# Stage joins and tile order in a three-part encoder layer: columns, key loads and the last normalisation moved; attention tiles in another order

**Profiler page.** How to read it: one execution, slowest core, us unless ns; L and a number is a source line. 1 busy time by engine, 2 the same in 40 slices (tenths; PEclk the granted TensorE clock), 3 DMA queues, 4 the chain that set the end, 5 groups by cost and what they waited for, 6 DMA issues and landing times.

```text
span 2610.1 us, 41658 instructions; the slowest of 8 cores (2584.1 to 2610.1 us)
## 1 busy us (share of the span) xinstructions
PE 1999.1 (77%) x12864; PEld 996.8 (38%) x13091; DVE 994.0 (38%) x1856; ACT 928.2 (36%) x1571; POOL 903.0 (35%) x1498
## 2 busy tenths in 40 slices
PE   1999999874788888136777787878745199999997
PEld 1545444432344444002233334533322045544443
DVE  0212431122344444237666664155432132253224
ACT  1221421111244444136666664366543031141111
POOL 1001441124355566235543333134452201053015
PEclk9999999987899999556667666576656599999998
DMA  9577558774777785721011025701011547534402
GB/s 168 95 116 117 123 117 145 115 170 128 164 184 171 180 175 115 149 54 34 27 35 43 29 58 117 143 31 37 27 45 61 132 90 124 101 117 98 80 17 97
DMA packets 215076, 262.91 MB, mean 101 GB/s; under 512 B 119871, under 2 KB 148292, under 8 KB 213582
## 3 DMA queue, kind: packets, MB, share of 16 engines
q0 software_dynamic: 54896, 112.75, 27.9%
q1 hardware_dynamic: 159966, 147.48, 19.0%
HBM read 302.65 MB, written 76.56 MB: 145 GB/s over the span
## 4 chain that ended last, share of the span: by engine, by line
PE 51%; issue 11%; POOL 10%; DVE 9%; DMA 8%; ACT 6%; SPq 4%; DVEq 0%; POOLq 0%; ACTq 0%
PE p_pA L611 12%; PE p_pB L617 12%; PE p_pY L663 7%; PE p_Gb L878 6%; PE p_P L1583 3%; DMA s_XR<-xin 2%; PE p_P L1521 2%; DMA s_BIG<-w_condP 2%; PE p_P L1519 2%; POOL s_XO L370 1%; PE p_Yc L1459 1%; ACT s_E L1609 1%; ACT s_JA L1602 1%; POOL s_Tc L1801 1%; POOL s_T L368 1%
## 5 line engine op out<-in xcount | busy, mean ns | idle before, releaser
L611 PE MATMUL p_pA<-s_BIG 128*128 128x512 bf16 (+1 forms) x1710 | 360.2, 351 | 21.7 <-ACT s_S L457 7.5
L617 PE MATMUL p_pB<-s_BIG 128*128 128x512 bf16 (+1 forms) x1732 | 358.8, 348 | 1.5
L663 PE MATMUL p_pY<-s_WD,s_H 128*128 128x512 bf16 x1464 | 325.6, 381 | 19.8 <-DVE s_T L540 14.8
L526 DVE TENSOR_TENSOR s_H<-s_S,p_pB 128x512 bf16<-128x512 f32 (+1 forms) x220 | 133.4, 608 | 532.9 <-PE p_pB L617 523.0
L457 ACT ACTIVATE s_S<-p_pA 128x512 f32<-128x512 f32 (+1 forms) x220 | 117.2, 534 | 524.0 <-PE p_pA L611 524.0
L1679 DVE TENSOR_SCALAR_CACHE_REDUCE s_JD<-s_I,s_BS 128x256 bf16<-128x256 f32 (+14 forms) x270 | 235.9, 874 | 167.4 <-POOL s_BS L1773 157.9
L1602 ACT ACTIVATE s_JA<-s_I,s_BS 128x256 bf16<-128x256 f32 (+14 forms) x270 | 222.1, 822 | 160.4 <-POOL s_BS L1773 92.2
L1609 ACT ACTIVATE s_E<-p_P 128x1024 bf16<-128x1024 f32 x153 | 155.8, 1018 | 234.8 <-PE p_P L1521 161.9
L611 PEld LDWEIGHTS p_pA<-s_BIG 128*128 128x128 bf16 x1760 | 158.7, 99 | 184.9 <-issue 28.8
L617 PEld LDWEIGHTS p_pB<-s_BIG 128*128 128x128 bf16 x1760 | 160.1, 98 | 168.8 <-issue 4.9
L663 PEld LDWEIGHTS p_pY<-s_WD,s_H 128*128 128x128 bf16 x1496 | 145.7, 98 | 193.3 <-issue 23.2
(11 more groups left out here) (199 smaller groups left out, 2773.2 us busy)
## 6 DMA issues: line engine op xcount, KB each, us to landing
s_BIG<-f1gu POOLq DMA_DIRECT2D x44, 512.0 KB, 8.4
s_BIG<-f2gu POOLq DMA_DIRECT2D x44, 512.0 KB, 6.1
s_BIG<-w_condP POOLq DMA_DIRECT2D x36, 512.0 KB, 10.5
ct_scratch<-s_PO SPq DMA_DIRECT2D x40, 256.0 KB, 3.5
s_XR<-xin SPq DMA_DIRECT2D x17, 512.0 KB, 8.3
xs_scratch<-s_XO SPq DMA_DIRECT2D x17, 512.0 KB, 3.9
s_TAB<-k_rtab SPq DMA_DIRECT2D x17, 512.0 KB, 6.9
s_XRc<-xs_scratch SPq DMA_DIRECT2D x17, 512.0 KB, 4.0
```

Of the source, the lines that this page charges most:

```text
L526: e.tensor_tensor(out=H[:, st[2], s0:s0 + sn], in0=S[m % 2][:, 0:sn], in1=pB[m % 2][:, 0:sn], op=ALU.mult).then_inc(*hit(s + "_h", m))
L611: ins = e.matmul(pA[m % 2][:, 0:sn], lhsT=w[:, 0, kc, :], rhs=xmT[:, kc, s0:s0 + sn], start=(kc == 0), stop=(kc == 7))
L617: ins = e.matmul(pB[m % 2][:, 0:sn], lhsT=w[:, 1, kc, :], rhs=xmT[:, kc, s0:s0 + sn], start=(kc == 0), stop=(kc == 7))
L663: ins = e.matmul(pY[half][:, :], lhsT=H[:, f, l0:l0 + 128], rhs=WD[:, f, half * 512:(half + 1) * 512], start=(f == 0), stop=(f == NFC - 1))
```

**Timings so far.**

| what | value |
|---|---|
| time, median of 3 | 2602.86 us (2597.04 to 2604.36) |
| the profiled execution: its own time | 2611.38 us |
| its span | 2610.1 us |
| granted TensorE clock, slowest core, mean | 0.831 |
| TensorE busy | 1999.1 us (77%) |
| VectorE, ScalarE, GpSimd busy | 994.0, 928.2, 903.0 us (38, 36, 35%) |
| FFN 1, from the start to its fence | about 0 to 634 us |
| projection and retention | about 634 to 1068 us |
| attention | about 1068 to 2057 us |
| FFN 2 | from about 2057 us |

**Reference program.**

```python
x <- LN(ALPHA*x + 0.5*(1+g1)*SwiGLU1(mod1(x)))                      # FFN 1
x <- LN(ALPHA*x + (1+g2)*W_out[ retention | sparse attention ](mod2(x)))
x <- LN(ALPHA*x + 0.5*(1+g3)*SwiGLU2(mod3(x)))                      # FFN 2

def dsa_attend(q, iq, iw, qpos, k, v, ik, topk):        # topk = 256
    s = einsum('bqhd,bsd->bqhs', iq, ik) * IDX_DH**-0.5
    index_score = einsum('bqh,bqhs->bqs', iw, relu(s))
    index_score = where(key < limit(qpos), index_score, NEG)
    idx = top_k(index_score, topk)
    return softmax_attention(q, k[idx], v[idx])
```

**Patch.** At the joint of FFN 1 and projection, the first two normalised tiles are loaded and the scale and shift columns worked out before the fence. At the joint of projection and attention, only the keys and values of two tiles are loaded ahead of the rest, the others just ahead of the tile that needs them. At the joint of attention and FFN 2, the normalisation buffers stay in place across the joint, and the last tile's normalisation is issued behind it; FFN 2 loads its column constants first and takes its tiles in the order of `TILES`. `TILES` itself alternates large and small tiles.

```diff
-TILES = [1, 3, 5, 7, 9, 11, 13, 15, 16, 14, 12, 10, 8, 6, 4, 2, 0]
+TILES = [1, 8, 3, 10, 5, 12, 7, 14, 16, 6, 15, 4, 13, 11, 2, 9, 0]
```

Joint of FFN 1 and projection:

```diff
+def normalised(c, e, t):
+    e.dma_start(out=c.NBI[t % 2][:], in_=c.NS[t * 128:(t + 1) * 128, :]).then_inc(*c.tk.hit("b_nb%d" % (t % 2), t, 16))
...
@@ ffn_stage, sp
+                    if t == 12 and which == 1:
+                        for j in range(2):
+                            e.wait_ge(*at(s + "_ns%d" % j, j))
+                            normalised(c, e, j)
...
@@ ffn_stage, dve, after the last conditioning columns
+                    if st[1] == 5:
+                        e.wait_ge(*own(s + "_mod"))
+                        e.wait_ge(*at("u_lc", 0))
+                        input_columns(e, c.XG[:], c.XH[:], c.LC, 3, s + "_modc")
...
@@ second_stage, sp
             load(e, 0)
-            for i, (dst, src) in enumerate(((LC, "lnc1"), (GC, "gc"), (CMASK, "cmask"), (ACOS, "acos"), (ASIN, "asin"))):
+            load(e, 1)
+            for i, (dst, src) in enumerate(((GC, "gc"), (CMASK, "cmask"), (ACOS, "acos"), (ASIN, "asin"))):
                 e.dma_start(out=dst[:], in_=A[src]).then_inc(*hit("b_cn", i, 16))
             for b in range(4):
                 e.dma_start(out=S0[b][:], in_=A["sret"][b].rearrange("h k v -> k h v")).then_inc(*hit("b_s0", b, 16))
-            load(e, 1)
...
@@ second_stage, dve
-            e.wait_ge(*at("b_cn", 4))
-            e.tensor_tensor(out=XG[:], in0=c.MODT[:, 32:40, :], in1=lg, op=ALU.mult).then_inc(*hit("b_c0"))
-            e.tensor_tensor(out=XH[:], in0=c.MODT[:, 32:40, :], in1=lb, op=ALU.mult).then_inc(*hit("b_c0"))
```

Joint of projection and attention:

```diff
@@ third_stage, sp
-            for t in range(NT):
-                e.dma_start(out=KT[:, t, :, :].rearrange("p a b -> p (a b)"), in_=c.ATS[t][:, 512:1024]).then_inc(*hit("c_kt%d" % (t // 4), t, 16))
-                e.wait_ge(*at("c_one", 0))
-                e.dma_start(out=V[:, t, :, 0:64], in_=c.VTS[t].rearrange("p (h d) -> p h d", d=64)).then_inc(*hit("c_kt%d" % (t // 4), ("v", t), 16))
-                if t == 3:
-                    gate_rows(c, e, GB, 0, "c_gb")
...
+            kv = [0]
+            keys(e, kv, 2)
+            gate_rows(c, e, GB, 0, "c_gb")
...
                     if r + 2 < NT:
                         iload(e, r + 2)
+                    keys(e, kv, (TILES[r] | 1) + 1 if st[1] < 16 else 16)
+                    if st[1] == 16:
+                        keys1(e, 16)
```

Joint of attention and FFN 2:

```diff
@@ third_stage
-            store(e, NT - 1)
+            c.tail_sp = lambda e: store(e, NT - 1)
-            normalise(e, NT - 1)
+            c.tail_act = lambda e: normalise(e, NT - 1)
+            c.tail_pool = last_tile
+        def last_tile(e):
+            constants(e, NT - 1)
             affine(e, NT - 1)
-        fence(c)
+        fence(c, keep=("c_res", "c_n1", "c_var", "c_root", "c_rs", "c_n", "c_nb", "c_p", "c_x", "c_ns0", "c_ns1", "c_xs0", "c_xs1"))
...
@@ ffn_stage, sp
             if which == 2:
+                e.dma_start(out=LC[:], in_=A["lnc2"]).then_inc(*hit(s + "_lc", 0, 16))
                 for t in range(9):
-                    e.dma_start(out=H[:, 13 + t, 0:1024], in_=x_bf[t * 128:(t + 1) * 128, :]).then_inc(*hit(s + "_xb%d" % ((t > 0) + (t > 3)), t, 16))
+                    e.dma_start(out=H[:, 13 + t, 0:1024], in_=rows_of(x_bf, tile[t])).then_inc(*hit(s + "_xb%d" % ((t > 0) + (t > 3)), t, 16))
+                c.tail_sp(e)
...
@@ ffn_stage, pool, after the first six weight loads
+            if which == 2:
+                c.tail_pool(e)
@@ ffn_stage, act, at the start
+            if which == 2:
+                c.tail_act(e)
```

More of the change, by code:

```diff
@@ L199, with rows_of @@
 SUBS = [[(0, 512), (512, 512), (1024, 128)], [(0, 512), (512, 512)]]
+def rows_of(ap, t):
+    return ap[t * 128:(t + 1) * 128, :]
 def by_vector(t):
@@ L246, in ffn_items, with __init__ @@
     return items
+class Norm:
+    def __init__(self, c, es):
+        self.GB = c.sb(es, "GB", [128, 2, D])
+        self.LNG = c.sb(es, "LNG", [128, D])
+        self.LNB = c.sb(es, "LNB", [128, D])
+        self.T = [c.sb(es, "T%d" % i, [128, D]) for i in range(2)]
+        self.XR = [c.sb(es, "XR%d" % i, [128, D]) for i in range(2)]
+        self.XO = [c.sb(es, "XO%d" % i, [128, D]) for i in range(2)]
+        self.st = [c.sb(es, "st%d" % i, [128, 2, 6]) for i in range(2)]
+        self.mv = [c.sb(es, "mv%d" % i, [128, 4]) for i in range(2)]
 def gate_rows(c, e, GB, i, name):
@@ L261, in ffn_stage @@
     order = ffn_order(which)
+    tile = list(range(NT)) if which == 1 else TILES
     s = "u" if which == 1 else "w"
@@ L269, in ffn_stage @@
         ps = lambda name, shape, dt=F32: c.ps(es, name, shape, dt)
-        BIG = c.BIG if which == 1 else sb("BIG", [128, NSLOT * 2048 + 8 * 1152], BF16)
+        BIG = c.BIG if which == 1 else sb("RING", [128, NSLOT * 2048], BF16)
         RING = [BIG[:, i * 2048:(i + 1) * 2048] for i in range(NSLOT)]
-        xmT = BIG[:, NSLOT * 2048:].rearrange("p (k n) -> p k n", k=8)
+        xmT = BIG[:, NSLOT * 2048:].rearrange("p (k n) -> p k n", k=8) if which == 1 else sb("xmT", [128, 8, 1152], BF16)[:]
         WD = sb("WD", [128, NFC, D], BF16)
@@ L275, in ffn_stage @@
         S = [sb("S%d" % i, [128, 512]) for i in range(2)]
[L276 to L282, removed]
+        if which == 1:
+            NR = Norm(c, es)
+        else:
+            NR = c.NR
+        GB, LNG, LNB, T, XR, XO, st_, mv = NR.GB, NR.LNG, NR.LNB, NR.T, NR.XR, NR.XO, NR.st, NR.mv
+        NB = [sb("NB%d" % i, [128, D], BF16) for i in range(2 if which == 1 else 0)]
         XB = [sb("XB%d" % i, [128, D], BF16) for i in range(3)]
         XF = sb("XF", [128, 8, 128])
-        st_ = [sb("st%d" % i, [128, 2, 6]) for i in range(2)]
-        mv = [sb("mv%d" % i, [128, 4]) for i in range(2)]
         c5 = sb("c5", [128, 8, 5])
@@ L334, in sp @@
                     t = st[1]
+                    if t == 12 and which == 1:
+                        for j in range(2):
+                            e.wait_ge(*at(s + "_ns%d" % j, j))
+                            normalised(c, e, j)
+                    if t == 0 and which == 2:
+                        for j in range(2):
+                            e.wait_ge(*own("c_xs%d" % j))
+                        e.wait_ge(*at("c_res", NT - 1))
                     if t >= 2:
                         e.wait_ge(*at(s + "_res", t - 2))
-                    e.dma_start(out=XR[t % 2][:], in_=x_res[t * 128:(t + 1) * 128, :]).then_inc(*hit(s + "_xr%d" % (t % 2), t, 16))
+                    e.dma_start(out=XR[t % 2][:], in_=rows_of(x_res, tile[t])).then_inc(*hit(s + "_xr%d" % (t % 2), t, 16))
                     if t >= 1:
@@ L347, in store @@
             dst = c.XS if which == 1 else A["y"]
-            e.dma_start(out=dst[t * 128:(t + 1) * 128, :], in_=XO[t % 2][:]).then_inc(*hit(s + "_xs%d" % (t % 2), t, 16))
+            e.dma_start(out=rows_of(dst, tile[t]), in_=XO[t % 2][:]).then_inc(*hit(s + "_xs%d" % (t % 2), t, 16))
         def item(e, key):
@@ L358, in xload @@
             name = "sw_" + s + "xb%d" % t if t < 9 else "sw_" + s + "xc%d" % (t % 3)
-            e.dma_start(out=dst, in_=x_bf[t * 128:(t + 1) * 128, :]).then_inc(*hit(name, t, 16))
+            e.dma_start(out=dst, in_=rows_of(x_bf, tile[t])).then_inc(*hit(name, t, 16))
         def affine(e, i):
@@ L429, in act @@
                         if t == 1:
-                            e.wait_ge(*at(s + "_mod", 0))
+                            e.wait_ge(*at(s + "_mod", 0 if which == 1 else "xh"))
                         xfree(e, t)
@@ L491, in dve @@
                             e.wait_ge(*own(s + "_xmD"))
-                        e.tensor_tensor(out=by_sequence(XF[:], t), in0=by_sequence(TPB[ntr[t]], t), in1=columns(XG, t),
+                        e.tensor_tensor(out=by_sequence(XF[:], tile[t]), in0=by_sequence(TPB[ntr[t]], tile[t]), in1=columns(XG, tile[t]),
                                         op=ALU.mult).then_inc(*hit(s + "_xf"))
                         e.wait_ge(*own(s + "_xf"))
-                        e.tensor_tensor(out=by_sequence(xmT[:, :, l0:l0 + 128], t), in0=by_sequence(XF[:], t),
-                                        in1=columns(XH, t), op=ALU.add).then_inc(*hit(s + "_xmD", t))
+                        e.tensor_tensor(out=by_sequence(xmT[:, :, l0:l0 + 128], tile[t]), in0=by_sequence(XF[:], tile[t]),
+                                        in1=columns(XH, tile[t]), op=ALU.add).then_inc(*hit(s + "_xmD", t))
                 elif st[0] == "cols":
                     e.wait_ge(*at(s + "_lc", 0))
[L499 to L502, removed]
+                    input_columns(e, XG, XH, LC, 6, s + "_mod")
                 elif st[0] == "m":
@@ L530, in dve @@
                     T_, st2, mv_ = T[i % 2], st_[i % 2], mv[i % 2]
-                    kind = 0 if i < 16 else 1
+                    kind = 0 if tile[i] < 16 else 1
                     if i == 0:
@@ L535, in dve @@
                         e.wait_ge(*at(s + "_gst", 1))
```

(83 more changed lines are left out.)

23 lines of the change are left out of this document (8 added, 15 removed).

**Forecast.** The prediction priced waiting at three joints and the bisection chain's pace in the attention's early small-tile rounds. Savings of 33 + 22 + 3 + 10 = 68 us gave about 2535 us; it predicted 2537, range 2495 to 2582.

**After the run.** Change in run time: -1.3%.

The changed kernel takes 2566.73 us (median of 4 runs, 2564.53 to 2574.77) against 2601.66 us before in the same comparison (2597.04 to 2604.36). The ratio is 0.9873, with a 95% interval of 0.9847 to 0.9899: 33 us less, or 26 to 40. Runs in which one half of the chip ran slower are left out of every ratio. In the later timings the kernel before took about 2610 us, so kernels are compared by their ratio to it, and a difference between two ratios is given in microseconds of 2602.

The account below looks back on a forecast made before the run.

Parts of the forecast that it names:

- the entry of the attention: Entering the attention, TensorE waits 43.5 us for the third tile's index queries behind all keys; 33 us of it saved.
- the entry of the second FFN: Entering FFN 2, an earlier fence for weight loads and constants first in the queue save 22 us.
- the entry of the projection: Entering the projection, columns and first tiles come 25 us earlier, but GpSimd waits for the retention state; 3 us saved.
- the new order of tiles: In the attention's body, alternating large and small tiles leaves fewer rounds paced by the bisection chain; 10 us saved.
- The mis-sized term: Entering the attention, with two tiles of keys ahead, about twenty smaller loads stay in front of the index queries.
- its split: Entering FFN 2, about 8 us from the earlier fence and some 14 from the constants being first.
- The clock, named as the strongest way to the other side: In the attention's body, clock 0.56 instead of 0.64 costs 87 us, ending at 2632 us; slower was given 0.05.

**Why the prediction was half right.**

The kernel was forecast at 2537 us, 65 less than before, and came out 33 less (ratio 0.9873, interval 0.9847 to 0.9899). That is faster, as forecast, but by half the amount: clear of the noise, and yet within the 2% that count as the same time, to which the forecast had given a chance of 0.04. The forecast was a sum of four gains: 33 us at the entry of the attention, 22 at the entry of the second FFN, 3 at the entry of the projection and 10 from the new order of tiles, so 58 for the joints and 10 for the order. Changed alone, the three joints measured 45 us (ratio 0.9827, interval 0.9806 to 0.9848). With the new order as well it was 12 us less than that, where 10 more were forecast.

The main cause of the gain is two joints. From the attention's first index product to the mask of its first tile the time fell from 68.3 to 46.2 us on the mean of the cores, because the loads of the keys no longer stand before a small load that TensorE waits for. From the attention's last output product to the last input transposes of the second FFN it fell from 315.1 to 294.1 us, in the main, going by what is left when the constants' 3.8 us are taken off, because the next stage's loads no longer wait for the last tile's normalisation. The joint before the projection gave nothing, and the new order of tiles took a part of the gain back.

**Entry of the attention: the mechanism was right, the size was not.** The forecast read a wait of 43.5 us for the third tile's index queries, which stood in SyncE's list behind the keys of all tiles, and took 33 us of it as saved. The stretch lost 22, or 25 where the tiles kept their old order (43.5 us). With all keys loaded ahead again, and the rest of the change kept, the stretch went back from 46.2 to 70.4 us and the kernel took 22 us more (ratio 0.9956 against 0.9873). The mis-sized term is what stays in front. The forecast left 10 us for about twenty smaller loads. SyncE issued the first key load at 1063.6 us and the index queries only at 1086.7, so the loads between take 23 us to issue (52 before), and 12.4 of these pass while the gate rows are issued. The pair of small loads then ended TensorE's wait 7.3 us after its second one was issued, against 3.2 before. In the changed kernel:

```profile
1068.48 10.33 SPq L270 DMA_DIRECT2D s_GB<-gate_scratch  x1
1078.85 2.04 SPq L272 DMA_DIRECT2D s_GB<-gate_scratch  x4
...
1086.66 0.32 SPq L1458 DMA_DIRECT2D s_iqT<-at_scratch  x1
```

And before the change, in the same place:

```profile
1074.15 9.63 SPq L1360 DMA_DIRECT2D s_KT<-at_scratch  x1
...
1089.69 0.66 SPq L252 DMA_DIRECT2D s_GBc<-gate_scratch  x1
```

The rows give the start, the time that SyncE needed to issue, and what was loaded. The gate rows are first used some 110 us later, but the 10.33 us are not shown to be theirs. Before the change the same row took 0.66 us to issue, and a key load, which then stood sixth in SyncE's list as the gate row does now, took 9.63. So loading the gate rows later may only move this time to the next load; no run tried it. Where tiles kept their old order the wait that was left measured 20.4 us, which is 23 less than before. The new order puts a larger second tile into the gap, so that the wait itself is 11.2 us, but the stretch is 2.7 us longer with it (46.2 against 43.5 us).

**Entry of the second FFN: the sum was right by luck, its split was wrong.** Forecast were 22 us, 8 from the earlier fence and 14 from the constants now being loaded first; measured were 21. With the constants put back behind the tiles the stretch grew by only 3.8 us, and the time did not move (ratio 0.9876). So some 17 of the 21 us belong to the rest: the fence no longer waits for the last tile's normalisation, and the second FFN begins with a tile that was finished long before, where it used to begin with the one attended last. GpSimd issued the first weight loads 2.9 us after the last output product began, at 2013.6 against 2010.7 us, where before they came 21.5 us after it, at 2059.2 against 2037.7. No run isolates the fence or that order; their share is the difference. The forecast read the constants as the wait that ended last, and before they were, 25 us behind the first tile, which TensorE took at 2062.0 us, 3.5 after its issue. It carried that gap over. But with the fence opened earlier six weight loads are under way when SyncE issues its own, so the first tile takes 15 us and is itself the wait that ends last (31.1 us); and even where the constants were put behind the tiles, they came only some 9 us after the first tile, no longer 25. The rows of before, then of the changed kernel:

```profile
2058.57 4.49 SPq L315 DMA_DIRECT2D s_H<-n_scratch  x9
2059.15 3.35 POOL L355 DMA_DIRECT2D s_BIG<-f2gu  x6 [5.59 <-issue]
2062.03 1.01 PE L596 MATMUL p_tp<-s_identb,s_H 128*128 128x128 bf16 x8 [23.93 <-DMA s_H<-n_scratch]
```

```profile
2013.61 3.34 POOL L382 DMA_DIRECT2D s_RING<-f2gu  x6 [5.46 <-issue]
2026.80 5.44 SPq L332 DMA_DIRECT2D s_H<-n_scratch  x9
2042.13 1.01 PE L638 MATMUL p_tp<-s_identb,s_H 128*128 128x128 bf16 x8 [31.09 <-DMA s_H<-n_scratch]
```

**Entry of the projection: the reason was right, and the experiment shows it.** The forecast gave only 3 us to columns and tiles made ready 25 us earlier, since GpSimd waits for the retention state before it rounds the queries. The first products did start at 636 us, 4 us behind their input's transposes and not 24 as before, and still the time from those transposes to the first transposes of the rotated queries stayed at 39.3 us (38.9 before). With the state's rounding moved behind the second tile's queries, it fell to 23.5 us and the kernel took 17 us less (ratio 0.9807). The Trainium skill ("PSUM — Partial Sum Buffer", section "Engine vs sequencer instructions") says that the queues of ScalarE, VectorE and GpSimd are strictly first in, first out; this trace agrees, with GpSimd idle for 32.67 us on a state that is used only by the last tile, while the queries it could have rounded were ready from 644 us on.

**The order of tiles: this step failed.** The forecast said that alternation leaves fewer rounds that the bisection chain paces, and took 10 us. The order alone measured 1.0012 of before (0.9999 to 1.0025), so nothing to 6 us slower; the joints without it measured 0.9827, 12 us less than with it, though the intervals of these two just touch. From the first tile's mask to the last output product the profiles say the same: 892.9 to 898.2 us in five with the new order, 888.2 to 890.5 in three with the old one. The forecast's gain of 10 us is excluded; the loss is small, 3 us by one pair of timings and 12 by the other. The forecast looked at the ends only. There it was right: TensorE was busy for 39 of 50 us in an early window instead of 34, and for 42 instead of 31 in a late one. But past the middle, where large tiles were together before, it was busy for 104 of 150 us instead of 116. (On the mean of the eight cores the gains are 6 and 12 us and the loss is 20.) The pairing moved idle time and did not remove it: TensorE waited as long as before for the end of the bisection (30.4 us, before 31.6), and its index products waited 82 us instead of 38 for VectorE and ScalarE to free their bank. Part of this only changed place: on the mean of the cores all waits of TensorE in these 900 us rose by 16 us. That the copies queue behind bisection passes in those engines' lists is the likely reason, but no run took it apart, and so the cause of these longer waits stays open.

**The clock, named as the strongest way to the other side, did not move.** The forecast feared a fall to 0.56 in the body of the attention, which by its estimate would have cost 87 us; the granted clock there was 0.64 before and 0.65 after.

**What to carry to other kernels.**

When an early start is bought at a joint, follow each engine's list to the next thing it waits for: 25 us of earlier columns gave nothing until the wait for a load that only the seventeenth tile needs was taken out of GpSimd's way. Count what stays in a DMA queue ahead of the urgent load by the issue times of the trace, not by the number of loads, and look whether a long issue stays in its place when another load stands there. And judge a reordering of unequal work by the whole stage: the idle time it fills at the ends has to be compared with what it opens in the middle.

**What was not expected of the hardware.**

At the entry of the attention the sixth load that SyncE issued held it for 7.7 to 12.1 us, on every core of all eight profiled kernels, where most loads beside it took 0.3 to 0.6. It did so whichever load stood sixth: a key load of 128 KB in the kernels that load all keys ahead, a gate row of 512 KB in the others. The same gate row took 0.44 us to issue at the last joint of the changed kernel. The DMA engines were busy for 0.89 of the time around it; what SyncE waited for is not shown. An urgent load of 4 KB issued behind it waits for that issue too.

Loads under way also make a later load slower after its issue, on another engine's queue too. The weight loads that GpSimd now issues 19 us sooner at the last joint did this to the input tiles: the first of them took 3.5 us before, and now it was issued at 2026.8 us and ended TensorE's wait at 2042.1, in a stretch whose DMA share was 0.99:

```profile
2026.00:2043.00 17.00, 0.87 (x8) 0.78 (x8) 0.51 (x3) 0.00 (x0) 1.53 (x1) 0.50 0.99 216
```

The Trainium skill ("Trainium Kernel Development and Optimization", section "Key Constraints") says that loads issued by SyncE, ScalarE and GpSimd all run on the same 16 DMA engines and interleave; the share of 0.99 with both queues open agrees.
